# Inverting 64-token triangles on 32x32 tiles in a hybrid recurrent decoder step

## The chip, the cores and the metric

The kernel runs on one core of a Trainium2 chip. The metric is device microseconds of one execution. The core has five engines with instruction streams of their own: TensorE (PE; its weight loads are shown as PEld), VectorE (DVE), ScalarE (ACT), GpSimd (POOL) and SyncE (SP, which here only issues weight DMAs). They are kept in order by semaphores that the program writes out by hand.

## The reference

One inference step of a four-layer decoder trunk, for a prompt of 256 tokens and 8 sample sequences of 4 tokens each, all in fp32, model width 1024. Layers 0 and 3 mix tokens with RWKV-7, layer 1 with gated DeltaNet in chunks of 64, layer 2 with HGRN2. Each mixer is followed by a gated ConvFFN of width 2816, and each sub-layer has a norm before and after. What matters here is the DeltaNet chunk:

```python
L = jnp.where(strict, jnp.einsum('nbhik,nbhjk->nbhij', kb, k) * decay, 0.0)
eye = jnp.eye(C, dtype=jnp.float32)
Tinv = lax.linalg.triangular_solve(eye + L, jnp.broadcast_to(eye, L.shape),
                                   left_side=True, lower=True, unit_diagonal=True)
u = Tinv @ (v * beta[..., None])
wk = Tinv @ (kb * jnp.exp(gc)[..., None])
```

For each head and each chunk of 64 tokens, the inverse of a 64x64 unit lower triangle is needed. The reference runs RWKV-7 token by token; the kernel brings it to the same chunked form, so each RWKV layer also needs one inverse for each of 16 heads and four chunks. The reference's outputs are the two results, 256 and 32 rows of 1024, and the states of all layers.

## The kernel before

All activations lie with features on the 128 partitions, as eight tiles of 128 x 288 (256 prompt and 32 sample tokens). Weights come in slabs of 128 x 2048 through a ring of four. For the large products each fp32 slab is split into a rounded part (ScalarE, `w_hi`) and a rest (VectorE, `split_lo`), likewise each input, and `three` (L536) runs three rounded matmuls for one fp32 product.

**The inverses.** `invert64` (L684 on TensorE, L2733 on VectorE) handles two chunks at a time, so an RWKV layer calls it twice; DeltaNet has one call of its own (`gdn_invert`, L3050) for its four chunks of eight heads, two tiles' worth. A chunk tile `LT[g]` is 128 x 512: eight column blocks of 64, and in each block the upper and the lower 64 partitions hold one 64x64 triangle each. `TT` holds the inverse turned and `TF` the inverse, both start as identity plus the first off-diagonal, and `levels64` (L707, L2750) doubles the finished blocks in five levels, h = 2, 4, 8, 16, 32. At each level and for each of two tiles g:

- TensorE multiplies L by TF for every triangle, 16 matmuls of 64x64 (L722);
- VectorE masks the result with `low64[:, l]`, 128 x 512, into `EL` (L2755);
- TensorE multiplies that with `TT` and `TF`, 64x64 stationary with 32 moving columns, 16 matmuls for the update of TF (L734, not at the last level) and 16 for that of TT (L737);
- VectorE adds each to half the columns of TF and TT, 128 x 256 each (L2764, L2766).

Between these steps stand `unit(between)` calls. In the RWKV layers ("woven") they take the next piece of other work of the layer from a generator (`first_fill`, `second_fill`): sample states, products and turns for the chunk recurrences, and parts of the recurrence itself. The order in which TensorE, VectorE and ScalarE see these pieces is thus fixed when the program is built, and each engine goes through it in order.

**The FFN input.** `ffn` (L2583) first splits a weight slab, then scales all eight tiles by the norm (`pre_norm`, L2529), waits for the last, and then subtracts ScalarE's rounded copy from each of the eight (`x_split`), and splits the second slab. ScalarE makes those copies in its own order: after rstd come the rounded part of the second slab, two copies of the convolution history, and then the eight roundings. TensorE's first FFN product takes the tiles one by one as `x_split` counts up.

**The result.** At the end TensorE (L1719) waits for all eight tiles of X, turns 128-token blocks back to rows, four feature tiles into one PSUM bank, and ScalarE (L2480) copies two banks into one of two halves of `tm` and stores the block; the sample block waits until both prompt stores have landed, since it reuses a half.

**The masks.** POOL builds all constant masks at the start (L3484 to L3548), and then does the state work of the first layer.

Of the kernel before, what the change touches and what calls it, by code (L numbers as in the profile page):

```python
# [92 lines left out]
def build(nc, A, OUT):  # L93
    ctx = ExitStack()
    with ctx:
# [48 lines left out]
        low64 = sb("low64", [P, CH_LEVELS, CH])  # L144
        mask64 = sb("mask64", [P, 4, CH])
# [62 lines left out]
        EL = [heads64(ysb[:, i, :]) for i in range(2)]  # L208
# [248 lines left out]
        def _(pe):  # L457
# [249 lines left out]
            def levels64(tt_, names_, between, woven=False):  # L707

                kt = [0, 0]
                for l in range(1, CH_LEVELS):  # L710
                    h = 1 << l
                    ke = [0, 0]
                    for g in range(2):
# [13 lines left out]
                    for g in range(2):  # L727
                        b = 2 + g if woven else 4 + g
                        pe.wait_ge(drained["vector"], ke[g] + 1)
                        pe.wait_ge(*freed(b))  # L730
                        for c in range(KC):
                            if l < CH_LEVELS - 1:
                                for rows in HALF:
                                    nc.tensor.matmul(bk[b][rows, c * 32:c * 32 + 32].rearrange("p (b t) -> p b t", t=h),  # L734
                                                     tt_[g][rows, c, :], halves(EL[g][rows, c, :], h, 0), start=True, stop=True)
                            for rows in HALF:
                                mm = nc.tensor.matmul(bk[b][rows, 256 + c * 32:288 + c * 32].rearrange("p (b t) -> p b t", t=h),  # L737
                                                      EL[g][rows, c, :], halves(tt_[g][rows, c, :], h, 1), start=True, stop=True)
                            if woven and c == 3:
                                unit(between)  # L740
# [978 lines left out]
            pe.wait_ge(sem("x_ready"), after(pe, "x_ready", 2 * DEPTH * KC))  # L1719
            for blk, n in enumerate((P, P, NS)):  # L1720
                for q in range(2):
                    b = 2 * (blk % 2) + q
# [10 lines left out]
        def _(act):  # L1733
# [38 lines left out]
            def psb():  # L1772
                return bk[act_bank[n_taken["n"] - 1]]
# [704 lines left out]
            y = tm[:, :, :]  # L2478
            hear_conv_out()
            for blk, n in enumerate((P, P, NS)):  # L2480
                g = blk % 2
                if blk == 2:
                    act.wait_ge(sem("y_out"), 32)
                for q in range(2):
                    act.wait_ge(filled["scalar"], take())
                    fn(tm[0:n, g, q * 512:(q + 1) * 512], psb()[0:n, :], ACT.Copy).then_inc(drained["scalar"], 1)
                    act.wait_ge(drained["scalar"], n_taken["n"])
                dst = OUT["y_prompt"][0, blk * P:blk * P + n] if blk < 2 else OUT["y_sample"].rearrange("b t f -> (b t) f")
                act.dma_start(dst, tm[0:n, g, :]).then_inc(sem("y_out"), 16)

# [12 lines left out]
        def _(dve):  # L2503
# [229 lines left out]
            def invert64(r, between):  # L2733
                for g in range(2):
# [4 lines left out]
                    tt(TT[n], LT[g], over(mask64[:, 2, :], KC, CH)).then_inc(signal("vector_chain"), 1)  # L2739
                    dve.wait_ge(filled["vector"], take())  # L2740
# [1051 lines left out]
```

## Time and profile before

| | |
|---|---|
| three runs | 2284.8, 2292.86, 2296.56 us |
| profiled execution | 2283.04 us |
| its span, first to last instruction | 2281.3 us |
| mean granted TensorE clock | 0.939 of full speed |
| PE busy | 2055.3 us (90%), 23459 matmul records |
| DVE busy | 1483.9 us (65%), 2211 instructions |
| ACT busy | 974.1 us (43%) |
| POOL busy | 550.4 us (24%) |
| instruction queue q8 | 186 packets, 3.05 MB |

Busy time is the union of an engine's instructions. PE's busy time counts overlapping matmuls once, and the ends of matmuls are modelled. "x" numbers count instructions; an fp32 matmul leaves two records, a rounded one leaves one. In answers about idle time, `[0.75 <-issue]` says that the engine sat idle for 0.75 us and that nothing which the profile shows released it. At the start POOL's last mask instruction before its state work is at 49.46 us, its first copy of that work at 49.62, and TensorE turns what it copied at 65.58 us.

### The profile page before, as it was taken

The page shows a single profiled execution, that of the slowest core. Times are in us where ns is not written, and L with a number is a line of the kernel's source. Part 1 is how long each engine was busy: PE and PEld are TensorE (multiplying, and loading weights), DVE is VectorE, ACT ScalarE, POOL GpSimd, SP SyncE. Part 2 cuts the span into 40 slices and gives each one's busy share as a digit, 9 for nine tenths or more (in the row PEclk, how much of TensorE's full clock was granted, in tenths as well). Part 3 has the DMA queues.
Part 4 walks back from the last instruction along what each step waited for, and adds up shares of the span by engine and source line. Part 5 has one row for each costly group of instructions (what it writes and reads, how often), then busy time and mean ns, then how long its engine had stood idle before and what let it go on. Part 6 is the DMA issues. An engine that isn't in the chain of part 4 may idle for free.

```text
span 2281.3 us, 54685 instructions
## 1 busy us (share of the span) xinstructions
PE 2055.3 (90%) x23459; PEld 1891.9 (83%) x23459; DVE 1483.9 (65%) x2211; ACT 974.1 (43%) x1657; POOL 550.4 (24%) x934
## 2 busy tenths in 40 slices
PE   4999988999899787899989797999979899789997
PEld 3898867999778675799979776899958788679997
DVE  4785454896467556499645674898267655549963
ACT  3641134554456303455535434555345411345543
POOL 8000000453023211046201450365000200005520
PEclk9999998999989879899999888999979899989999
DMA  3430122555333323255535253354434101225542
GB/s 97 145 117 23 30 67 76 165 164 163 115 100 123 114 61 90 76 165 166 164 121 159 92 164 120 111 167 158 131 94 152 65 22 32 69 74 167 167 154 79
DMA packets 272112, 257.77 MB, mean 113 GB/s; under 512 B 30708, under 2 KB 267222, under 8 KB 271870
## 3 DMA queue, kind: packets, MB, share of 16 engines
q1 hardware_dynamic: 221472, 219.49, 30.0%
q10 hardware_dynamic: 45870, 20.44, 3.4%
q0 software_dynamic: 4528, 14.33, 2.3%
q8 instruction: 186, 3.05, 0.6%
q14 instruction: 56, 0.46, 0.1%
HBM read 235.69 MB, written 18.54 MB: 111 GB/s over the span
## 4 chain that ended last, share of the span: by engine, by line
PE 53%; DVE 6%; ACT 3%; issue 2%; ACTq 1%; POOL 0%; DMA 0%; DVEq 0%; POOLq 0%
PE wide L537 7%; PE wide L538 7%; PE wide L539 7%; PE bank L537 7%; PE bank L539 6%; PE bank L538 6%; DVE arena L2519 3%; PE wide L548 1%; PE wide L737 1%; DVE arena L2516 1%; PE wide L722 1%; PE wide L734 1%; ACT arena L1744 1%; PE bank L488 1%; PE wide L488 1%
## 5 line engine op out<-in xcount | busy, mean ns | idle before, releaser
L2519 DVE TENSOR_TENSOR w_lo<-ring,w_hi 128x2048 fp32r<-128x2048 f32 (+1 forms) x208 | 477.9, 2299 | 301.0 <-ACT w_hi L1744 298.1
L537 PE MATMUL wide<-arena_rounded,w_hi 128*128 128x288 f32 x1632 | 497.5, 305 | 51.6 <-DVE arena_rounded L2519 35.1
L537 PE MATMUL bank<-arena_rounded,w_hi 128*128 128x288 f32 x1632 | 491.2, 301 | 11.4 <-issue 11.4
L538 PE MATMUL wide<-arena_rounded,w_hi 128*128 128x288 f32 x1632 | 490.4, 300 | 0.0
L539 PE MATMUL wide<-arena_rounded,w_lo 128*128 128x288 f32 x1632 | 488.8, 300 | 0.0
L538 PE MATMUL bank<-arena_rounded,w_hi 128*128 128x288 f32 x1632 | 486.3, 298 | 0.0
L539 PE MATMUL bank<-arena_rounded,w_lo 128*128 128x288 f32 x1632 | 485.1, 297 | 0.0
L1744 ACT ACTIVATE w_hi<-ring 128x2048 fp32r<-128x2048 f32 (+1 forms) x208 | 391.6, 1884 | 141.1 <-PE bank L539 71.4
L537 PEld LDWEIGHTS wide<-arena_rounded,w_hi 128*128 128x128 f32 x1632 | 315.1, 193 | 64.9 <-issue 41.6
L537 PEld LDWEIGHTS bank<-arena_rounded,w_hi 128*128 128x128 f32 x1632 | 311.1, 191 | 12.8 <-issue 11.9
L2516 DVE SCALAR_TENSOR_TENSOR arena<-arena,pv 128x304 f32<-128x304 f32 (+2 forms) x512 | 303.3, 602 | 25.1 <-ACT arena L1744 9.6
L538 PEld LDWEIGHTS wide<-arena_rounded,w_hi 128*128 128x128 f32 x1632 | 315.7, 193 | 0.4
L539 PEld LDWEIGHTS wide<-arena_rounded,w_lo 128*128 128x128 f32 x1632 | 315.9, 194 | 0.0
L538 PEld LDWEIGHTS bank<-arena_rounded,w_hi 128*128 128x128 f32 x1632 | 311.4, 191 | 0.6
L539 PEld LDWEIGHTS bank<-arena_rounded,w_lo 128*128 128x128 f32 x1632 | 311.8, 191 | 0.0
L1744 ACT ACTIVATE arena<-wide 128x32 f32<-128x32 f32 (+4 forms) x347 | 109.8, 347 | 382.5 <-PE wide L539 210.3
L1744 ACT ACTIVATE arena<-bank 128x32 f32<-128x32 f32 (+4 forms) x292 | 84.4, 324 | 282.4 <-PE bank L539 146.2
L3592 POOL COPY arena<-arena 128x16 f32<-128x16 f32 (+1 forms) x200 | 157.8, 789 | 183.0 <-DVE arena L2516 169.4
L2519 DVE TENSOR_TENSOR arena<-arena 128x256 f32<-128x256 f32 (+6 forms) x326 | 176.2, 565 | 38.9 <-ACT arena L1744 24.8
L1744 ACT ACTIVATE arena<-arena 128x288 f32<-128x288 f32 (+6 forms) x327 | 169.1, 546 | 59.5 <-DVE arena L2516 37.5
L3601 POOL COPY arena<-arena 128x2 f32<-128x2 f32 (+1 forms) x200 | 92.0, 460 | 178.0 <-ACT arena L1744 171.8
L2516 DVE SCALAR_TENSOR_TENSOR arena<-arena,pv,rstd 128x288 f32<-128x288 f32 x128 | 61.9, 512 | 107.8 <-ACT rstd L1744 107.8
(486 smaller groups left out, 2698.8 us busy)
## 6 DMA issues: line engine op xcount, KB each, us to landing
ring<-in_ffn_w_up SPq DMA_DIRECT2D x88, 1024.0 KB, 5.1
ring<-in_ffn_w_down SPq DMA_DIRECT2D x32, 896.0 KB, 4.7
ring<-in_rwkv_w_rkv SPq DMA_DIRECT2D x24, 1024.0 KB, 5.3
ring<-in_ffn_w_down SPq DMA_DIRECT2D x16, 1024.0 KB, 5.1
ring<-in_gdn_w_in SPq DMA_DIRECT2D x16, 1024.0 KB, 5.7
ring<-in_hgrn_w_in SPq DMA_DIRECT2D x16, 1024.0 KB, 5.4
ring<-in_rwkv_w_o SPq DMA_DIRECT2D x8, 1024.0 KB, 5.1
sraw<-in_state_rwkv_wkv POOLq DMA_DIRECT2D x32, 128.0 KB, 3.1
```

The costliest lines, as they stand in the source:

```text
L488: mm = nc.tensor.matmul(bk[b][0:m, 0:T], w(k, q), rhs(k), start=(k == 0), stop=(k == nk - 1))
L537: nc.tensor.matmul(out, wh, xh, start=first, stop=False)
L538: nc.tensor.matmul(out, wh, xl, start=False, stop=False)
L539: return nc.tensor.matmul(out, wl, xh, start=False, stop=last)
L548: mm = nc.tensor.matmul(bk[b][:, 0:T], ones[:, :], src[:, c, :], start=(c == 0), stop=(c == KC - 1))
L722: mm = nc.tensor.matmul(bk[b][rows, c * 64:c * 64 + 64], LT[g][rows, c, :], TF[g][rows, c, :], start=True, stop=True)
L734: nc.tensor.matmul(bk[b][rows, c * 32:c * 32 + 32].rearrange("p (b t) -> p b t", t=h), tt_[g][rows, c, :], halves(EL[g][rows, c, :], h, 0) ...
L1744: return nc.scalar.activation(out, in_, f, bias=bias, scale=scale)
L2516: return V.scalar_tensor_tensor(out=out, in0=a, scalar=s, in1=b, op0=o0, op1=o1)
L2519: return V.tensor_tensor(out, a, b, op)
L3592: G.tensor_copy(s[:, :, 0:lead], hv[:, :, :, c]).then_inc(signal("hist_in"), 1)
L3601: G.tensor_copy(lv[:, 0, :, c], ext[:, NPR:NPR + lead])
```

## The change

Three things are edited.

1. Levels 1 to 4 of each inverse work on the two diagonal 32x32 blocks of each triangle alone, held compactly: `TF32` and `TT32` are 128 x 256, and each product is done by quarters of 32 partitions, four matmuls of 32x32 where two of 64x64 stood. The last level joins the two blocks: one product of the off-diagonal 32x32 with the inverse of one block, one with the other, and the identity to move the second block's inverse to its place. New masks are `low32`, `one32`, `upper32`. The start of an inverse is a function `small_inverses`, used by both kinds of layer.
2. The eight FFN input tiles are scaled and subtracted in one pipeline, the subtraction two tiles behind.
3. The result is turned and copied in two halves of the features: the first half of all three blocks when four tiles of X are ready, then the second; the three blocks have stages of their own, so no store is waited for.

```diff
             def levels64(tt_, names_, between, woven=False):       (TensorE)
...
+                quarters = [(i % 2, rows) for i, rows in enumerate(FOUR)]
+                    last = l == CH_LEVELS - 1
...
-                            for rows in HALF:
-                                mm = nc.tensor.matmul(bk[b][rows, c * 64:c * 64 + 64], LT[g][rows, c, :], TF[g][rows, c, :],
-                                                      start=True, stop=True)
+                            if last:
+                                for i in (0, 2):
+                                    mm = nc.tensor.matmul(bk[b][FOUR[i + 1], c * 32:c * 32 + 32], LT[g][FOUR[i], c, 32:64],
+                                                          TF32[g][FOUR[i], c, :], start=True, stop=True)
+                            else:
+                                for odd, rows in quarters:
+                                    mm = nc.tensor.matmul(bk[b][rows, c * 32:c * 32 + 32], LT[g][rows, c, 32 * odd:32 * odd + 32],
+                                                          TF32[g][rows, c, :], start=True, stop=True)
...
-                        b = 2 + g if woven else 4 + g
+                        b = 2 + g
...
+                        if last:
+                            for i in (1, 3):
+                                nc.tensor.matmul(bk[b][FOUR[i], 256:512].rearrange("p (c t) -> p c t", c=KC), ident[FOUR[i], FOUR[i]],
+                                                 TT32[g][FOUR[i], :, :], start=True, stop=True)
...
+                            if last:
+                                for i in (1, 3):
+                                    mm = nc.tensor.matmul(bk[b][FOUR[i - 1], 256 + c * 32:288 + c * 32], EL[g][FOUR[i], c, :],
+                                                          TT32[g][FOUR[i], c, :], start=True, stop=True)
+                            else:
+                                for odd, rows in quarters:
+                                    nc.tensor.matmul(bk[b][rows, 256 + c * 16:272 + c * 16].rearrange("p (b t) -> p b t", t=h),
+                                                     TT32[g][rows, c, :], halves(EL[g][rows, c, :], h, 0), start=True, stop=True)
+                                for odd, rows in quarters:
+                                    mm = nc.tensor.matmul(bk[b][rows, 384 + c * 16:400 + c * 16].rearrange("p (b t) -> p b t", t=h),
+                                                          EL[g][rows, c, :], halves(TT32[g][rows, c, :], h, 1), start=True, stop=True)
...
+            for q in range(2):                                     (TensorE, the result)
+                pe.wait_ge(sem("x_ready"), (2 * DEPTH - 1) * KC + 4 * (q + 1))
+                for blk, n in enumerate((P, P, NS)):
+                    b = 3 * q + blk
...
             def ffn(i):                                            (VectorE)
-                pre_norm("ffn_pre", i, "h_to_split")
-                for c in range(KC):
-                    dve.wait_ge(sem("x_hi"), after(dve, "x_hi"))
-                    tt(act3r("H")[:, c, :], H[:, c, :], act3r("A4")[:, c, :], ALU.subtract).then_inc(signal("x_split"), 1)
+                dve.wait_ge(sem("rstd_ready"), after(dve, "rstd_ready"))
+                for step in range(KC + 2):
+                    if step < KC:
+                        stt(H[:, step, :], X[:, step, :], pcol("ffn_pre", i, step), rstd[:, :]).then_inc(signal("h_to_split"), 1)
+                    if step >= 2:
+                        dve.wait_ge(sem("x_hi"), after(dve, "x_hi"))
+                        tt(act3r("H")[:, step - 2, :], H[:, step - 2, :], act3r("A4")[:, step - 2, :],
+                           ALU.subtract).then_inc(signal("x_split"), 1)
...
+            def small_inverses(g):                                 (VectorE)
+                def pieces(dst, other, src, mask):
+                    tt(dst, src[:, :, 0:32], over(mask[:, 0:32], KC, 32))
+                    return tt(other, src[:, :, 32:64], over(mask[:, 32:64], KC, 32))
+                pieces(TT32[g], EL[g], LT[g], mask64[:, 2, :]).then_inc(signal("vector_chain"), 1)
+                dve.wait_ge(filled["vector"], take())
+                pieces(TF32[g], EH[g], heads64(psb()), low64[:, 0, :]).then_inc(drained["vector"], 1)
...
+                tt(TT32[g], TT32[g], EL[g], ALU.add).then_inc(signal("vector_chain"), 1)
+                tt(TF32[g], TF32[g], EH[g], ALU.add).then_inc(signal("vector_chain"), 1)
+                tt(TT32[g], TT32[g], over(one32[:, :], KC, 32), ALU.add)
+                tt(TF32[g], TF32[g], over(one32[:, :], KC, 32), ALU.add).then_inc(signal("inverse_begun"), 1)
...
             def levels64(tt_, between, woven=False):               (VectorE)
-                        tt(EL[g], heads64(psb()), over(low64[:, l, :], KC, CH)).then_inc(drained["vector"], 1)
+                        if last:
+                            ins = V.tensor_copy(EL[g], x)
+                        else:
+                            ins = tt(EL[g], x, over(low32[:, l, :], KC, 32))
...
+                        if last:
+                            ts(tt_[g][:, :, 0:32], TT32[g], upper32[:, 0:1])
+                            ins = V.tensor_copy(tt_[g][:, :, 32:64], heads64(psb()[:, 256:512]))
...
+            for i, rows in enumerate(FOUR):                        (POOL)
+                odd = i % 2
+                copied(low32[rows, :, :], low64[rows, :, 32 * odd:32 * odd + 32])
+                copied(one32[rows, :], mask64[rows, 3, 32 * odd:32 * odd + 32])
+                G.memset(upper32[rows, :], 1.0 - odd).then_inc(signal("gpsimd_chain"), 1)
```

## Rows read from the trace of the kernel before

**Rows 1.** The page's chain that ended last, shares of the span by engine.

```profile
PE 53%; DVE 6%; ACT 3%; issue 2%; ACTq 1%; POOL 0%; DMA 0%; DVEq 0%; POOLq 0%
```

**Rows 2.** Stretches: window, us, busy time (and count) by engine, PEclk, DMA share, GB/s.

```profile
154.20:281.00 126.80, 120.96 (x3774) 106.36 (x3774) 69.76 (x130) 19.00 (x37) 8.17 (x12) 0.95 0.10 25
1812.60:1935.00 122.40, 116.38 (x3760) 103.20 (x3762) 67.92 (x126) 18.46 (x36) 8.18 (x12) 0.97 0.10 26
799.00:860.00 61.00, 53.96 (x1254) 47.76 (x1256) 30.31 (x62) 1.80 (x5) 9.39 (x5) 0.79 0.19 55
188.50:240.50 52.00, 48.46 (x1649) 45.12 (x1642) 25.55 (x48) 9.86 (x19) 5.45 (x8) 1.00 0.14 34
```

**Rows 3.** Timeline of TensorE, first inversion: start us, us, engine, line, operation, tiles, count.

```profile
156.28 1.02 PE L999 MATMUL wide<-arena 64*32 64x32 f32 x96
...
159.25 0.35 PE L1013 MATMUL bank<-arena 64*32 64x64 f32 x9
160.35 0.54 PE L1013 MATMUL bank<-arena 64*32 64x64 f32 x23 [0.75 <-issue]
160.82 1.15 PE L722 MATMUL wide<-arena 64*64 64x64 f32 x32
161.89 1.10 PE L1029 MATMUL bank<-ident,arena 64*32 64x64 f32 x64
163.29 0.31 PEld L722 LDWEIGHTS wide<-arena 64*64 64x64 f32 x8 [0.47 <-DVE arena L2519]
163.78 0.78 PEld L722 LDWEIGHTS wide<-arena 64*64 64x64 f32 x24 [0.18 <-issue]
...
165.47 0.28 PE L734 MATMUL wide<-ysb,arena 64*64 64x32 f32 x4
...
165.70 0.28 PE L734 MATMUL wide<-ysb,arena 64*64 64x32 f32 x4
...
167.40 0.24 PE L737 MATMUL wide<-arena,ysb 64*64 64x32 f32 x1 [0.34 <-issue]
```

**Rows 4.** DMA queues from 188.5 to 240.5 us: packets, MB, share of 16 engines.

```profile
q8 instruction: 13, 0.21, 1.6%
```

**Rows 5.** Groups by line and shape on VectorE, 154 to 281 us: busy, mean ns.

```profile
L2519 DVE TENSOR_TENSOR ysb<-wide,low 128x512 f32<-128x512 f32 x20 | 13.8, 691 | 10.8 <-PE wide L722 10.4
...
L2519 DVE TENSOR_TENSOR nu<-wide,mask 128x256 f32<-128x256 f32 x1 | 0.4, 414 | 0.0
```

**Rows 6.** Timelines of VectorE, ScalarE and TensorE at the second FFN's input.

```profile
954.47 3.52 DVE L2516 SCALAR_TENSOR_TENSOR arena<-arena,pv,rstd 128x288 f32<-128x288 f32 x8
958.02 3.08 DVE L2519 TENSOR_TENSOR arena_rounded<-arena,arena_rounded 128x288 fp32r<-128x288 f32 x8
961.03 2.28 DVE L2519 TENSOR_TENSOR w_lo<-ring,w_hi 128x2048 fp32r<-128x2048 f32 x1
...
957.26 2.77 ACT L1744 ACTIVATE arena_rounded<-arena 128x288 fp32r<-128x288 f32 x8
967.35 0.47 ACT L1744 ACTIVATE arena<-wide 128x256 f32<-128x256 f32 x2 [7.32 <-PE wide L539]
...
958.63 0.58 PE L537 MATMUL wide<-arena_rounded,w_hi 128*128 128x288 f32 x1 [4.60 <-DVE arena_rounded L2519]
```

**Rows 7.** Timelines of TensorE and ScalarE at the end.

```profile
2270.64 1.97 PE L564 MATMUL bank<-ident,arena 128*128 128x128 f32 x8 [6.45 <-DVE arena L2519]
...
2277.70 1.21 ACT L1744 ACTIVATE tm<-bank 32x512 f32<-32x512 f32 x2 [2.69 <-DMA out_y_prompt<-tm]
2278.94 0.34 ACTq L2489 DMA_DIRECT2D out_y_sample<-tm  x1
```

**Rows 8.** A stretch as in rows 2, and TensorE's timeline near 282 us.

```profile
170.00:175.00 5.00, 5.00 (x44) 3.07 (x42) 2.05 (x4) 0.00 (x0) 0.00 (x0) 0.50 0.01 3
...
282.03 0.42 PE L956 MATMUL wide<-ring 64*64 64x64 f32 x4
282.24 0.42 PE L959 MATMUL wide<-tm,ring 64*64 64x64 f32 x4
```

More of the change, by code:

```diff
@@ L144, in build @@
         low64 = sb("low64", [P, CH_LEVELS, CH])
+        low32 = sb("low32", [P, CH_LEVELS, 32])
+        one32 = sb("one32", [P, 32])
+        upper32 = sb("upper32", [P, 1])
         mask64 = sb("mask64", [P, 4, CH])
@@ L207, in build @@
         NRB = [heads64(work[:, 3072 + i * 512:3584 + i * 512]) for i in range(2)]
-        EL = [heads64(ysb[:, i, :]) for i in range(2)]
+        EL = [heads64(ysb[:, i, 0:256]) for i in range(2)]
+        EH = [heads64(ysb[:, i, 256:512]) for i in range(2)]
+        TF32 = [heads64(Z[:, 1024 + i * 512:1280 + i * 512]) for i in range(2)]
+        TT32 = [heads64(Z[:, 1280 + i * 512:1536 + i * 512]) for i in range(2)]
         tmf = tm[:, :, :].rearrange("p a b -> p (a b)")
@@ L1717, in _ @@
             ffn(3)
[L1719 to L1722, printed above, removed]
+            for q in range(2):
+                pe.wait_ge(sem("x_ready"), (2 * DEPTH - 1) * KC + 4 * (q + 1))
+                for blk, n in enumerate((P, P, NS)):
+                    b = 3 * q + blk
                     pe.wait_ge(*freed(b))
@@ L2477, in _ @@
             ffn(3)
-            y = tm[:, :, :]
             hear_conv_out()
[L2480 to L2484, printed above, removed]
+            hear_state_out()
+            stages = (tm[:, 0, :], tm[:, 1, :], sout)
+            rows_out = (OUT["y_prompt"][0][0:P], OUT["y_prompt"][0][P:2 * P], OUT["y_sample"].rearrange("b t f -> (b t) f"))
+            for q in range(2):
+                for blk, n in enumerate((P, P, NS)):
                     act.wait_ge(filled["scalar"], take())
-                    fn(tm[0:n, g, q * 512:(q + 1) * 512], psb()[0:n, :], ACT.Copy).then_inc(drained["scalar"], 1)
+                    fn(stages[blk][0:n, q * 512:(q + 1) * 512], psb()[0:n, :], ACT.Copy).then_inc(drained["scalar"], 1)
                     act.wait_ge(drained["scalar"], n_taken["n"])
-                dst = OUT["y_prompt"][0, blk * P:blk * P + n] if blk < 2 else OUT["y_sample"].rearrange("b t f -> (b t) f")
-                act.dma_start(dst, tm[0:n, g, :]).then_inc(sem("y_out"), 16)
+                    if q:
+                        act.dma_start(rows_out[blk], stages[blk][0:n, :]).then_inc(sem("y_out"), 16)
             act.wait_ge(sem("y_out"), 48)
@@ L3062, in gdn_invert @@
                 for g in range(2):
-                    tt(TT[g], LT[g], over(mask64[:, 2, :], KC, CH)).then_inc(signal("vector_chain"), 1)
-                    dve.wait_ge(filled["vector"], take())
-                    tt(TF[g], heads64(psb()), over(low64[:, 0, :], KC, CH)).then_inc(drained["vector"], 1)
-                    dve.wait_ge(sem("vector_chain"), told["vector_chain"])
-                    tt(TT[g], TT[g], over(mask64[:, 3, :], KC, CH), ALU.add)
-                    dve.wait_ge(drained["vector"], n_taken["n"])
-                    tt(TF[g], TF[g], over(mask64[:, 3, :], KC, CH), ALU.add).then_inc(signal("inverse_begun"), 1)
-                    dve.wait_ge(sem("inverse_begun"), told["inverse_begun"])
+                    small_inverses(g)
                     next(between, None)
@@ L3546, in _ @@
             pool.wait_ge(sem("gpsimd_chain"), told["gpsimd_chain"])
+            for i, rows in enumerate(FOUR):
+                odd = i % 2
+                copied(low32[rows, :, :], low64[rows, :, 32 * odd:32 * odd + 32])
+                copied(one32[rows, :], mask64[rows, 3, 32 * odd:32 * odd + 32])
+                G.memset(upper32[rows, :], 1.0 - odd).then_inc(signal("gpsimd_chain"), 1)
+                pool.wait_ge(sem("gpsimd_chain"), told["gpsimd_chain"])
             G.memset(mark_cell[:, :], 1.0).then_inc(signal("masks_ready"), 1)
```

37 lines of the change are left out of this document (16 added, 21 removed).

## The prediction, made before the changed kernel was run

> **What bounds the kernel now.** I read the chain of waits first. TensorE holds 53% of it, and most of that is FFN products that the change leaves alone [rows 1]. The change lives in five inversions of 64x64 triangular tiles: two in each RWKV layer, one in the DeltaNet layer. The view by stretches sizes those: 126.8 us with 3774 matmul records, 122.4 us with 3762, and 61.0 us with 1256 [rows 2] (the weight-load count, where the two differ). An fp32 `nc.tensor.matmul` leaves two records here, each a weight load and a matmul; I call that a pair. In the RWKV stretches TensorE is in order and busy 95% of the time, with fill work between the levels, so it looks as if fewer array cycles would shorten them.
>
> The timeline says otherwise. At 160.35 a group stops after 9 pairs and goes on 0.75 us later, waiting for "issue", that is for nothing the profile shows. The same happens inside a level product (8 pairs, then 24 at 163.78) and again at 167.40 [rows 3]. Nothing in the program stands inside those groups. Count from the first stop to the second: 23 + 32 + 64 + 8 = 127 pairs. Between 188.5 and 240.5 TensorE ran about 1649 pairs, and the instruction queue moved 13 packets, 0.21 MB [rows 2, 4]: 127 pairs a packet, 16 KB each, so 64 bytes for each of 254 instructions. The stops are block boundaries of the instruction stream. From stop end to stop end takes 3.43 us, then 3.62 us [rows 3]; over the 13 packets it is 4.0 us. In the first of these blocks the work itself would have fitted in less, so in dense stretches TensorE runs as fast as blocks arrive: about 127 pairs every 3.4 to 4.0 us, some 28 ns a pair, whatever a pair computes.
>
> A sentence on a page, which the rest can do without: the Trainium skill, "Runtime: NRT & Kernel Launch", section "Instruction fetch mechanics", says that the sequencer refills in 16 KiB blocks of 256 instructions and that this is mostly hidden behind execution. The trace agrees on the size and disagrees on the hiding (0.75 us at one boundary). What the rule would give is the first rival.
>
> **The change, part by part.**
>
> *Levels 1 to 4.* Each product of 64x64 becomes two of 32x32, four quarters at a time. Per chunk and level the first product goes from 32 pairs to 64, the update from 64 to 128. Level 5: the first product keeps 32, the update goes from 32 to 36 (two identity products more). A chunk had 5x32 + 4x64 + 32 = 448 pairs and gets 4x64 + 32 + 4x128 + 36 = 836, which is 388 more. An inversion has two chunks: +776. RWKV layer: +1552; DeltaNet: +776; the program: +3880 pairs, 30.6 blocks.
>
> On the array this is cheaper. A 64x64 product group of 32 pairs takes 1.07 us to the next start, an update eight pairs in 0.23 us, 96 pairs on 64x32 tiles 1.02 us, 10.6 ns each [rows 3]. At 11 ns for a 32x32 pair the product costs 0.70 instead of 1.07, the update 1.41 instead of 1.84. If array time were the bound, an inversion would save 8x(0.37+0.43) plus little at level 5, 6.8 us, 34 us in all.
>
> By blocks it costs. First RWKV layer: (3774+1552)/127 = 41.9 blocks against 29.7. Before, 126.8/29.7 = 4.27 us a block: a floor near 3.6 us (107 us) and 20 us above it, in blocks with long 128x512 products, engine waits and a slow stretch. After, 41.9 x 3.6 = 151 us and what is left of the 20. Faster level work lets such blocks sink to the floor, so I keep about a third: 158 us, +31. Second RWKV layer: 41.8 blocks, 150 us, a third of 15.8 us: 156, +33. Bounds: every block at 3.43 with nothing above (144, +17 and +21), every block at 4.0 (168, +41 and +45). DeltaNet: 61.0 us for 9.9 blocks, 6.2 each, so blocks do not bind there now; waits between TensorE and VectorE at a partly lower clock do. After, 16.0 blocks x 3.6 = 58 us, so the floor comes up to today's time. Bounds: 16.0 x 3.43 = 55 (-6), and all added 6.1 blocks on top (+22). I take +5, near the floor, as level work itself gets shorter.
>
> *VectorE in the levels.* A mask over 512 columns takes 0.69 us, over 256 0.41 [rows 5]; a level's mask drops from the one to the other. The start has eight operations of 256 columns (3.3 us) for four of 512 (2.7 us), 0.6 us more for each of ten chunks, and the last level one more. In RWKV fill work and block waits cover that; in DeltaNet it can show for 1 us, inside my +5. Behind these waits on VectorE stand the masks of the fill, which the same blocks already hold back.
>
> *Banks.* In DeltaNet the update now reuses the bank of the first product. It waits for VectorE's reading of that bank anyway: nothing.
>
> *FFN input.* Today eight scalings run from 954.47, eight subtractions from 958.02. The new order starts the first subtraction after three scalings, but it needs ScalarE's rounded copy, and ScalarE's eight copies start only at 957.26, behind a weight split and the history [rows 6]. First subtraction at about 957.7 instead of 958.02: 0.3 us. Then scalings and subtractions share VectorE, and the eighth subtraction ends near 963 instead of 961.1, so the next weight split ends near 965 instead of 963.3. TensorE starts the first slab at 958.63, 0.6 us after that subtraction began, and its result is drained from 967.35 [rows 6], so the second slab is not wanted before 967. So -0.3 us for each of four FFNs, -1 us; bounds: 0, and +1 us each if TensorE got through the first slab so fast that VectorE's slower supply held it.
>
> *Result by halves.* Today the transposes start at 2270.64 after the last tile; the sample block waits 2.69 us for an output DMA, is copied until 2278.91, and its store is issued at 2278.94, 2.36 us before the span's end [rows 7]. After, three banks are turned and copied under the post norm. Behind the last tile stand three turns of some 0.9 us, copies beside them, the last ending near 2274.2, and 2.4 us of store: 2276.6, so -5 us. If the stores queue behind each other, -3.
>
> *Masks on POOL.* Twelve small operations, some 4 us, before its copy at 49.62. TensorE takes that copy's result at 65.58 (both are under time and profile), so over 10 us are in hand. VectorE wants the masks later still. Nothing; without the cover, up to 4 us.
>
> A second page speaks against the change: the Trainium skill, "TensorEngine Tiling (Array Packing)", section "Performance Considerations", puts about 60 cycles of overhead on each matmul and advises against tiling a dimension that is already small. By 25 ns (60 cycles at 2.4 GHz, an estimate from that page) 3880 pairs would add 97 us. The 10.6 ns pairs above [rows 3] show that this does not hold for pairs on different tiles.
>
> **Sum.** +31 + 33 + 5 - 1 - 5 = +63 us. The profiled execution took 2283.04 us, 1.7 us of it outside the span: 2346. It lies 9.8 us under the median of the three runs and below all three of them, so I add half of that gap in round figures: 2350 us.
>
> **Rivals.**
>
> 1. *The array is the bound and blocks arrive in time* (faster). Deciding point: whether a block arrives in under some 2.5 us when TensorE eats it faster. Then 34 us and the 6 us of the other edits come off: 2243. For it: TensorE 95% busy, the small level tiles. Against: the burst of 96 pairs at 10.6 ns was followed by a 0.75 us stop, not by more bursts [rows 3]. This is what the page on instruction fetch gives. Chance 0.14.
>
> 2. *Blocks come somewhat sooner than 3.4 us.* At 3.1 us the RWKV stretches take 130 us each, +3 and +7, DeltaNet -4, the rest -6: about 2283, and part of the way 2300. For it: the cycle was shorter after the denser block (3.43) than after the next (3.62). Against: no two stops here are closer. Chance 0.10, half of it within 0.5% of today.
>
> 3. *The clock falls.* It stood at 0.50 from 170 to 175 us and near 282 [rows 8], after stretches of little tiles, and there 64x64 pairs take 53 ns (four in 0.21 us) instead of 29. With smaller tiles and longer stops this could hold through the inversions: fill of 1982 pairs at 53 ns and 3344 level pairs at 22 ns are 179 us a layer, about 22 above my 157, and some 8 in DeltaNet: 2400. Chance 0.12.
>
> **How the numbers follow.** My forecast has 0.64. Its own range from the bounds is 2309 (+17 +21 -6 -6) to 2386 (+41 +45 +22 -5). The range given, 2285 to 2400, takes in most of rival 2 and the near half of rival 3; it leaves out rival 1 and the far half of rival 3, 0.2. About 0.5% (11 us) is what a measurement of this kernel tells from no change. Faster: 0.14 and a little of rival 2: 0.16. Within: 0.06. Slower: 0.78.
>
> **What would show it.** Right: 3880 pairs more; about 30 packets more in the instruction queue; in the RWKV stretches some 42 packets, 3.4 to 3.9 us apart, stops of 1 to 2.5 us on "issue" inside groups, 127 pairs apart; TensorE's busy share there well under 95%, VectorE's idle time longer before the level masks; the last store issued about 4 us behind the last tile of the post norm. Wrong: stretches of 115 us without stops (rival 1), packets 3 us apart (rival 2), or a granted clock near 0.5 through the inversions (rival 3). If the FFN's first product starts earlier by over 1 us, I misread what ScalarE holds back.

## The result and the profile after

The changed kernel takes 2375.4 us (median of four, 2364.81 to 2386.48) where the kernel before takes 2293.2 (2284.8 to 2296.56): a ratio of 1.0381, 95% interval 1.0344 to 1.0417. It is slower, by 82 us in the medians; 2350 had been forecast, with 2285 to 2400 as the range. The profiled execution took 2375.03 us, 92.0 more than the profiled one before.

The page of the kernel after: instruction count, TensorE's busy time, the instruction queue, and the chain's shares (as in [rows 1]).

```profile
span 2373.3 us, 62503 instructions
...
PE 2095.3 (88%) x27339; PEld 1912.8 (81%) x27339; DVE 1459.3 (61%) x2261; ACT 975.7 (41%) x1657; POOL 551.9 (23%) x946
...
q8 instruction: 216, 3.54, 0.6%
...
PE 53%; DVE 5%; issue 3%; ACT 2%; ACTq 1%; POOL 0%; DVEq 0%; POOLq 0%
```

TensorE has 27339 pairs, 3880 more, and the instruction queue 216 packets, 30 more, both as worked out. VectorE is busy 24.6 us less. "Issue" has gone from 2% to 3% of the chain.

The three stretches of [rows 2], between the same two pairs of the program as there: window, us, busy time (count) by engine, PEclk, DMA share, GB/s. (The start of the first is TensorE's pair with the same number, its end the one 1552 pairs further on, and so on.)

```profile
164.07:327.83 163.76, 134.31 (x5326) 113.06 (x5326) 61.58 (x150) 19.06 (x38) 8.17 (x12) 0.81 0.08 20
1859.06:2028.26 169.20, 143.90 (x5314) 120.31 (x5315) 59.91 (x146) 18.44 (x36) 8.19 (x12) 0.74 0.08 20
843.80:911.65 67.85, 48.32 (x2030) 41.16 (x2032) 24.85 (x67) 1.79 (x5) 9.39 (x5) 0.62 0.16 47
```

126.8, 122.4 and 61.0 us have become 163.8, 169.2 and 67.9: +37.0, +46.8 and +6.9, or 90.6 of the 92 us. TensorE's busy share fell from 95% to 82% and 85% in the RWKV stretches, and the granted clock with it, but its busy time there rose, from 121.0 to 134.3 and from 116.4 to 143.9 us. TensorE's time split by what ran, counted from one start to the next, in us before and after:

| stretch | level products | other products (the fill), the same pairs | standing still |
|---|---|---|---|
| RWKV, first | 55.2, then 47.6 | 65.6, then 86.5 | 5.3, then 29.0 |
| RWKV, second | 53.7, then 50.9 | 62.8, then 93.0 | 5.8, then 25.3 |
| DeltaNet | 35.7, then 26.1 | 18.2, then 22.2 | 6.7, then 19.4 |

The level products got cheaper on the array, by 20 us in all. What rose is the time without work, by 56 us, all of it on "issue", and the time of the other products, by 55 us. These ran at the lower clock and, in the first stretch, with 114 changes of tile size on TensorE instead of 49.

TensorE's timeline in the first inversion (as in [rows 3]), and the instruction queue's traffic in the whole first stretch (as in [rows 4]):

```profile
173.73 0.54 PE L1050 MATMUL bank<-ident,arena 64*32 64x64 f32 x24 [1.91 <-issue]
174.20 0.75 PE L735 MATMUL wide<-arena 32*32 32x32 f32 x64
174.88 0.65 PE L1050 MATMUL wide<-ident,arena 64*32 64x64 f32 x32
175.46 0.29 PE L755 MATMUL wide<-ysb,arena 32*32 32x16 f32 x7
177.38 0.18 PE L755 MATMUL wide<-ysb,arena 32*32 32x16 f32 x1 [1.62 <-issue]
...
180.99 0.23 PE L755 MATMUL wide<-ysb,arena 32*32 32x16 f32 x1 [1.71 <-issue]
```

```profile
q8 instruction: 41, 0.67, 1.7%
```

From the stop that ends at 173.73 to the one that ends at 177.38 TensorE runs 24 + 64 + 32 + 7 = 127 pairs in 3.65 us, and it stands still for 1.62 of them; the next block takes 3.61 us with 1.71 of standing. Both stops fall between two pairs of the same update on the same line, where the program has no wait. Before, such stops were 0.2 to 0.8 us long [rows 3]. 41 packets in 163.8 us are one for 4.0 us. The clock moves little of that. From one packet to the next it is on average 3.85 us in the first stretch and 3.83 in the second where the clock was full, 3.84 and 4.22 where it was at half, and 4.24 and 4.35 where it changed in between. No two lie closer than 3.3 us.

VectorE's level masks (as in [rows 5]: busy time, mean ns, idle time before them):

```profile
L2538 DVE TENSOR_TENSOR ysb<-wide,low 128x256 f32<-128x256 f32 x19 | 8.0, 422 | 18.0 <-PE wide L735 17.9
```

A mask fell from 691 to 422 ns, and the time VectorE waits for TensorE ahead of it rose from 10.8 to 18.0 us: VectorE gave time back and had no use for it.

The second FFN's input (as in [rows 6]), and the end (as in [rows 7]), from timelines of VectorE, TensorE and ScalarE:

```profile
1005.61 1.38 DVE L2535 SCALAR_TENSOR_TENSOR arena<-arena,pv,rstd 128x288 f32<-128x288 f32 x3
1008.87 0.46 DVE L2538 TENSOR_TENSOR arena_rounded<-arena,arena_rounded 128x288 fp32r<-128x288 f32 x1 [1.89 <-ACT arena_rounded L1765]
1009.48 0.58 PE L543 MATMUL wide<-arena_rounded,w_hi 128*128 128x288 f32 x1 [4.31 <-DVE arena_rounded L2538]
1013.99 2.29 DVE L2538 TENSOR_TENSOR w_lo<-ring,w_hi 128x2048 fp32r<-128x2048 f32 x1
...
2366.52 2.82 PE L570 MATMUL wide<-ident,arena 128*128 128x128 f32 x12 [1.33 <-DVE arena L2538]
2369.81 0.59 ACT L1765 ACTIVATE sout<-wide 32x512 f32<-32x512 f32 x1 [0.45 <-ACT tm L1765]
2370.43 0.34 ACTq L2509 DMA_DIRECT2D out_y_sample<-sout  x1
```

Counted from the first scaling, TensorE starts 3.87 us on instead of 4.16, the 0.3 us of the forecast, and behind the third scaling VectorE stands for 1.89 us and waits for ScalarE's rounded copy, as forecast. At the end the last store is issued 3.91 us behind the first turn of the last tiles instead of 8.30, and lands 0.5 us slower: the end is 3.9 us shorter.

One thing was not forecast: the first layer's opening large products end 9.8 us later, at 159.6 instead of 149.7, and start 8.8 later. In the stretch ahead of them TensorE was busy throughout, and its granted clock was 0.56:

```profile
59.00:74.40 15.40, 15.40 (x36) 10.30 (x35) 6.67 (x20) 6.11 (x13) 0.00 (x0) 0.56 0.40 109
```

In the profile before, the same stretch ended at 65.5, and the clock in its last 6.5 us was 1.00:

```profile
59.00:65.50 6.50, 6.50 (x27) 4.33 (x26) 4.40 (x14) 3.77 (x8) 0.00 (x0) 1.00 0.43 137
```

That is not the change's. The same products end at 148.1 in a kernel below that has the change's masks on POOL (half count), and the kernel without them that ran twice (FFN and result) ends them at 150.0 in one profile and at 158.5 in the other. What kept the clock down there is not shown. Without these 9.8 us the two profiled executions differ by 82.2 us, as the medians do.

### The profile page after: what moved, and what is told of

It reads as the page before. It is cut to its first block, busy times and chain, and to the rows that moved or that the text cites. A ratio compares the mean times of both kernels' runs of the same rounds, so it can differ in the third digit from the quotient of the medians.

```text
span 2373.3 us, 62503 instructions
## 1 busy us (share of the span) xinstructions
PE 2095.3 (88%) x27339; PEld 1912.8 (81%) x27339; DVE 1459.3 (61%) x2261; ACT 975.7 (41%) x1657; POOL 551.9 (23%) x946
## 4 chain that ended last, share of the span: by engine, by line
PE 53%; DVE 5%; issue 3%; ACT 2%; ACTq 1%; POOL 0%; DVEq 0%; POOLq 0%
PE wide L543 7%; PE bank L543 6%; PE wide L545 6%; PE wide L544 6%; PE bank L544 6%; PE bank L545 6%; DVE arena L2538 2%; PE wide L554 2%; DVE arena L2535 1%; PE wide L755 1%; ACT arena L1765 1%; PE wide L758 1%; PE wide L735 1%; PE wide L494 1%; PE bank L494 1%
## 5 line engine op out<-in xcount | busy, mean ns | idle before, releaser
L2538 DVE TENSOR_TENSOR w_lo<-ring,w_hi 128x2048 fp32r<-128x2048 f32 (+1 forms) x208 | 473.1, 2276 | 304.8 <-ACT w_hi L1765 302.0
```

What stands on the lines that cost most here:

```text
L2538: return V.tensor_tensor(out, a, b, op)
```

## The experiments

My theory was that of the prediction: the inversions are fed by blocks of 256 instructions, and the loss goes with the number of pairs. Against it stood the array's own time, VectorE's steps, the edits to FFN and result, and the clock. Ratios are to the kernel before on the same chip, with 95% intervals; an estimate in us from one takes 2290.

**The other two edits alone.** The kernel before with the new FFN pipeline and the result by halves:

```
+ for step in range(KC + 2):        # scale tile `step`, subtract tile `step - 2`
...
+ for q in range(2):                # halves of the features outermost
+     for blk, n in enumerate((P, P, NS)):
+         b = 3 * q + blk
```

> The kernel before with two parts of the change only: the FFN tiles multiplied and split in one pipeline, and the result turned by halves. The inverses are as before. By the sum of the prediction these give -1 and -5 us: about 2287 against 2293 of the kernel before, the end some 4 to 5 us shorter and each FFN input 0.3 us. If the loss of the change came from these parts (the longer wait of VectorE behind each tile, ScalarE's copies at the end), the time would be above 2300. If they do nothing, 2293.

Measured: 0.9936 (0.9911 to 0.996), 15 us less. The edited places gave what was forecast, 0.3 us at each FFN input and 3.9 us at the end, so 10 us more than these account for were missing. I ran it again, with more runs of both kernels:

> The same kernel as in the first experiment, beside the inverses alone. Its profile shows 5.1 us less at the places that were edited (four times 0.3 us at the FFN inputs, 3.9 us at the end), its median 15 us less. If only the edited places count: 0.997 to 0.998 of before, some 5 us. If the rest of the 15 us is real too: 0.993 to 0.994 again.

Measured: 0.9985 (0.9968 to 1.0002), 3 us less. The 15 us did not come back; what the edited places give did. The loss isn't here. Of the versions that leave nothing out this is the only one below the kernel before; by the repeat, by no more than can be told from no change.

**The inverses alone.**

```
- tt(EL[g], heads64(psb()), over(low64[:, l, :], KC, CH)).then_inc(drained["vector"], 1)
+ x = heads64(psb()[:, 0:256])
...
+     ins = tt(EL[g], x, over(low32[:, l, :], KC, 32))
... (all of levels64 and small_inverses as in the change; FFN and result as before)
```

> The kernel before with the new inverses alone: FFN and result as before. Theory of the instruction blocks: all of the loss, 30 blocks at 3.4 us less the 5 us that VectorE's and the array's smaller steps gave at equal counts, so +95 us (1.038 to 1.046 of before), and the FFN and result edits of the first experiment account for the rest down to the kernel after. If the parts were not additive (the FFN pipeline making the clock or the loads late once the inversions are longer), the inverses alone would stay at or below the 1.038 of the whole change.

Measured: 1.0468 (1.0441 to 1.0496), +107 us, a little above the window. All of the loss is here. With the other edits (0.9936 and 0.9985) the two parts should make 1.040 to 1.045, and the whole change measured 1.038 in its own set of runs. In this kernel's profile the first stretch takes 170.9 us for the same pairs, 7.1 more than in the change, at a clock of 0.76 instead of 0.81; the three stretches together take 10.9 more. Why the parts come to 5 to 16 us more than the whole stays open.

**Fewer pairs.** The kernel after, with so many level products left out in levels 2 to 4 that it has about as many pairs as the kernel before; its inverses are therefore not complete. E products are those whose result goes into `EL`, T products the updates of TF and TT.

```
- else:                                 # E products, levels 1 to 4
+ elif l == 1 or c >= 4:
...
- else:                                 # T products
+ elif l == 1 or c >= 6:
```

> The kernel after with fewer of its small products: in the doubling levels 2 to 4 of the inverses the E products of only four of the eight column blocks are made and the T products of only two; the rest is left out. That is 452 pairs per chunk instead of 836, where the kernel before has 448. VectorE's steps, the tile size, the turning of the waits and the FFN and result edits are the change's. Theory of the instruction blocks: the loss goes with the pairs, 2285 to 2295 (the kernel before, less about 5 us for FFN and result). Theory of the clock (small tiles lower it, and the lower clock costs what is lost): the inversions stay at a low clock, and 20 us or more of the loss of 82 stay, 2310 to 2330. Theory of VectorE's smaller steps: most of the loss stays, 2350 or more.

Measured: 0.9919 (0.9893 to 0.9944). Its three stretches, as those of the kernel after:

```profile
164.34:282.50 118.16, 104.10 (x3791) 85.45 (x3791) 61.04 (x148) 18.98 (x38) 8.17 (x12) 0.88 0.11 26
1805.29:1932.56 127.27, 109.47 (x3777) 89.73 (x3778) 60.07 (x145) 18.40 (x36) 8.19 (x12) 0.84 0.10 25
799.75:853.14 53.39, 39.53 (x1263) 32.50 (x1265) 26.09 (x67) 1.80 (x5) 9.39 (x5) 0.65 0.21 59
```

With VectorE's steps, the tile sizes and the waits of the change, but as many pairs as before, the whole loss is gone. And cheap pairs gain little: TensorE's busy time in the first stretch is 17 us less than before, the stretch only 9 us shorter, the second even 5 longer. In the three stretches together the level products take 70.5 us of TensorE instead of 144.6, and only 11 of these 74 us come off: it stands still for 28 us more, and the other products take 36 us more, at a clock below that of before (0.95, 0.97, 0.79).

**Half of that.** T products for four of the eight column blocks, all E products:

> The kernel after with half of what the kernel with equal counts left out: in levels 2 to 4 all E products are made, and the T products of four of the eight column blocks; the rest is left out. That is 644 pairs per chunk, between 452 and 836. Theory of the instruction blocks: time is a straight line in the pairs. From 452 pairs (0.9919 of before) to 836 (1.0381) the loss is 104 us for 30 blocks, 3.4 us each; half of it gives 1.015 of before, about 2323 (2310 to 2335). Theory that a threshold is crossed (a prefetch that holds up to some number of pairs and then fails): near either end, 2275 to 2290 or above 2355.

Measured: 1.0162 (1.012 to 1.0205); halfway between 0.9919 and 1.0381 is 1.0150. By these three points the loss is a straight line in the pairs. Over the 3840 pairs between the ends it is 0.0462 x 2290 = 106 us, for 30.2 blocks 3.5 us each. The slope alone does not tell blocks from array time, since each pair left out also takes its work along: of the 102 us between the three stretches of the two ends 54 are level products, 28 standing still and 19 other products.

**More pairs, everything else as before.**

```
+ if l < CH_LEVELS - 1:                 # ahead of the real products of the same bank
+     for i, rows in enumerate(FOUR):
+         nc.tensor.matmul(bk[b][rows, c * 32:c * 32 + 32], LT[g][rows, c, 32 * (i % 2):...],
+                          LT[g][rows, c, 0:32], start=True, stop=True)
```

> The kernel before, its 64x64 products and VectorE's work unchanged, with 768 idle 32x32 pairs per inversion (the change adds 776) whose results the real products overwrite. Theory of the instruction blocks: 768 pairs are three blocks per chunk of 256 pairs more each inversion, 30 in the whole program, at 2.8 us or more each: about +85 us, some +35 per RWKV layer and +7 in the DeltaNet, that is 2360 to 2390. Theory that the array's own time decides (a 32x32 pair takes some 11 ns in the kernel after where it isn't stopped): 768 x 11 ns = 8 us per inversion, +42 us, 2335. Theory that VectorE's smaller steps and the waits between PE and VectorE make the change slow: these are as in the kernel before, so nothing, 2290 to 2300.

Measured: 1.0654 (1.0619 to 1.0688), +149 us, far more than any theory said. TensorE's timeline shows why:

```profile
181.17 0.33 PE L739 MATMUL wide<-arena 32*32 32x32 f32 x8
181.44 0.42 PE L743 MATMUL wide<-ysb,arena 64*64 64x32 f32 x4
181.67 0.41 PE L746 MATMUL wide<-arena,ysb 64*64 64x32 f32 x4
182.00 0.33 PE L739 MATMUL wide<-arena 32*32 32x32 f32 x8
```

The round from 181.17 to 182.00 holds 16 pairs in 0.83 us, and "issue" stands nowhere. In this kernel's first RWKV layer the interval between the weight loads on the two sides of a change of tile size is 145 ns from 32x32 to 64x64 and 176 ns back (medians), 275 times in all: 44 us a layer. I had put the idle pairs between the real ones and so measured that. The run says nothing about blocks; the next one has the idle pairs in one group ahead of each product's real ones.

> The kernel before with the same 768 idle 32x32 pairs per inversion as in the padded kernel, but all of a product's idle pairs stand ahead of its real ones, so that the tile size changes twice a product instead of twice a column block. In the padded kernel each change cost 145 ns (32 to 64) or 176 ns (64 to 32), some 250 of them in an RWKV layer. Theory of the instruction blocks: 192 pairs per level and chunk are 1.5 blocks at 3.55 us (the block cycle of the first burst), 5.3 us, where the kernel before has 96 pairs of 29.8 ns, 2.9 us; 40 such levels and chunks, so about +95 us, 2370 to 2400. Theory of the array: per level and chunk 96 pairs of 7 ns and four changes of some 160 ns more, 1.3 us, 40 times, so +50 us, 2330 to 2350. If the changes of tile size are not what made the padded kernel so slow: 2440 as there.

Measured: 1.047 (1.0428 to 1.0511), or 2391 us: the block theory's window, well above the array's. Its stretches:

```profile
161.52:329.04 167.52, 148.57 (x5311) 128.85 (x5311) 69.83 (x130) 19.06 (x38) 8.16 (x12) 0.93 0.08 20
1870.94:2042.83 171.89, 154.73 (x5297) 135.56 (x5299) 68.26 (x126) 18.45 (x36) 8.19 (x12) 0.87 0.08 19
847.41:919.79 72.38, 61.47 (x2023) 54.64 (x2025) 29.80 (x61) 1.80 (x5) 8.53 (x5) 0.83 0.16 45
```

167.5, 171.9 and 72.4 us against the change's 163.8, 169.2 and 67.9, with VectorE's old 512-column steps, 64x64 tiles for all real products, and a clock of 0.93 instead of 0.81 in the first. What it has in common with the change is the pairs. Part of its excess is still the array: in the first stretch the level products, the idle ones among them, take 22 us more than before and TensorE stands still for 14 us more. So neither the size nor the likeness to the change is a proof by itself. The blocks show in the packets: where the clock was full they lie 3.74 and 3.75 us apart on average in the two RWKV stretches, against 3.85 and 3.83 in the change.

**A busier array.**

```
+ nc.tensor.matmul(bk[b], ones[:, :], low[:, 0:4, :].rearrange("p l t -> p (l t)"), start=True, stop=True)
```

> The kernel after with one idle 128x512 product (2 pairs) into the bank ahead of every E and T product, 20 per inversion, overwritten by the real one: 40 pairs per inversion more and a busier array. Theory of the instruction blocks alone: 200 pairs are 1.6 blocks, 5 us, and the idle products fall into the time in which the array waits for blocks anyway: 0 to +20 us against after, 2375 to 2395. Theory that the lower granted clock in the inversions costs a share of the loss by itself: the granted clock of the RWKV layers rises from 0.85 and 0.79 to above 0.9 and the time falls by 10 to 30 us, 2345 to 2365.

Measured: 1.0526 (1.0488 to 1.0565), 33 us more than the change: a miss for both theories.

```profile
162.77:336.05 173.28, 159.66 (x5407) 110.48 (x5407) 62.18 (x150) 19.07 (x38) 8.16 (x12) 0.96 0.08 19
1878.31:2057.32 179.01, 161.86 (x5393) 112.80 (x5395) 62.09 (x150) 18.44 (x36) 8.18 (x12) 0.95 0.08 19
```

The clock went up as wanted, from 0.81 and 0.74 to 0.96 and 0.95, and each stretch got 10 us longer, not shorter. That does not show the lower clock to be free: the idle products take 44 us of TensorE in each of these stretches, the rest of its work takes 18 and 26 us less than in the change, and it stands still for 16 and 8 us less. That all idle products would hide in the stops was too simple, and what a higher clock would give without them the run does not show.

**Blocks by themselves.** 1280 fp32 products ahead of the first layer, of each of three sizes:

```
+ for i in range(1280):
+     nc.tensor.matmul(bk[7][FOUR[i % 4], 0:32], ones[FOUR[i % 4], 0:32], ident[FOUR[i % 4], 0:32], ...)
+ for i in range(1280):                 # the same on 64x64 halves, then on 128x128
```

> The kernel before with three bursts ahead of the first RWKV layer, 1280 fp32 matmuls each (2560 pairs, about 20 blocks of instructions): of 32x32 quarters, of 64x64 halves, and of whole 128x128 tiles. Theory of the instruction blocks: 20 blocks at 3.4 to 3.8 us, so 68 to 76 us for the first and for the second burst alike, each with stops of 1 to 2 us at its block edges, while the third is bound by the array itself and has no stops. Theory of the array: the first burst takes 2560 x 11 ns = 28 us, less than half of the second. With all three the program would be some 300 us longer.

Busy time, mean ns, and idle time before the instructions:

```profile
L1713 PE MATMUL wide<-ident,ones 64*64 64x64 f32 x2560 | 76.5, 220 | 0.0
L1711 PE MATMUL wide<-ident,ones 32*32 32x32 f32 x2560 | 37.0, 231 | 33.6 <-issue 33.6
```

The small products take 37.0 + 33.6 = 70.6 us, 20 blocks of 3.5 us, and stand on "issue" for half of it. The 64x64 ones need 76.5 us of the array, 29.9 ns a pair, and never stop. The program took 2721 us, 430 more than before where some 300 had been expected: the 128x128 products alone took 286. So blocks were the bound for 32x32 pairs, and for 64x64 pairs the array was, by 8%. The prediction had read the 28 ns a pair of the kernel before as blocks alone.

Does that depend on the clock, and what do changes of tile size cost? The second set begins with 128x128 products, so that the small ones start at full clock:

> The kernel before with three other bursts ahead of the first RWKV layer: 640 fp32 products of whole 128x128 tiles (to bring the clock up), then 1280 of 32x32 quarters (2560 pairs, 20 blocks), then 160 times four 32x32 quarters and four 64x64 halves in turn (2560 pairs, 320 changes of tile size). Theory of the instruction blocks: the second burst takes 20 x 3.55 = 71 us again and its block cycle is the same while the granted clock is 1.0 and after it has fallen to 0.5. If the block cycle goes with the clock: it starts well below 3 us and grows. Theory of the tile size: the third burst takes 320 x 160 ns for the changes and 320 x 8 x about 20 ns between, some 90 us or more, and has no stops for blocks.

```profile
174.87 1.28 PE L1713 MATMUL wide<-ident,ones 32*32 32x32 f32 x128 [2.11 <-issue]
178.32 1.93 PE L1713 MATMUL wide<-ident,ones 32*32 32x32 f32 x128 [2.18 <-issue]
181.77 1.93 PE L1713 MATMUL wide<-ident,ones 32*32 32x32 f32 x128 [1.52 <-issue]
185.78 1.93 PE L1713 MATMUL wide<-ident,ones 32*32 32x32 f32 x128 [2.07 <-issue]
...
241.62 0.33 PE L1716 MATMUL wide<-ident,ones 32*32 32x32 f32 x8
241.88 0.48 PE L1718 MATMUL wide<-ident,ones 64*64 64x64 f32 x4
242.14 0.42 PE L1720 MATMUL wide<-ident,ones 64*64 64x64 f32 x4
242.50 0.33 PE L1716 MATMUL wide<-ident,ones 32*32 32x32 f32 x8
```

The clock by stretches of the same run:

```profile
171.00:177.50 6.50, 3.03 (x315) 2.81 (x315) 0.00 (x0) 0.00 (x0) 0.00 (x0) 1.00 0.02 5
177.70:240.60 62.90, 33.64 (x2237) 31.30 (x2240) 0.00 (x0) 0.00 (x0) 0.00 (x0) 0.50 0.02 4
241.00:381.00 140.00, 140.00 (x2551) 111.06 (x2548) 0.00 (x0) 0.00 (x0) 0.00 (x0) 0.50 0.01 2
```

It fell from 1.00 to 0.50 at 177.6 us. The 128 pairs of a block took 1.28 us before and 1.93 after. From stop end to stop end it is 3.45 us at the full clock (one block here and one in the first set) and 3.45 to 4.00, 3.6 on average, at half: for pairs this short the stop takes up nearly all that the work leaves. The queue's packet for the next block starts 1.0 to 1.6 us after a block is entered (18 blocks), and that block can be used 2.3 to 2.7 us later, whether 77 or 128 pairs had run by then. The third set took 140 us, 0.88 us for a round of 16 pairs and two changes; expected were 90 or more. Its clock stayed at 0.50 throughout, with TensorE busy all the time and no stop.

**Does a long block pay for short ones?**

```
+ for n in range(12):
+     # 128 products of 32x32 quarters, then 128 of 128x128
```

> The kernel before with one more kind of burst ahead of the first RWKV layer: twelve times 128 fp32 products of 32x32 quarters (256 pairs, two blocks, 1.9 us of array work at full clock) and 128 of whole 128x128 tiles (256 pairs, two blocks, 28.6 us). It asks whether a long block pays for the short ones behind it. Theory that blocks are fetched several ahead, so that only the mean counts: 48 blocks in 366 us, 7.6 us a block, no stops. Theory that only the next block is fetched, some 1.1 us after one is entered, so that each block costs the longer of its own work and about 3.5 us: one or two stops of up to 2.5 us in every run of small products, 390 to 410 us.

```profile
98.20 1.77 PE L1712 MATMUL wide<-ident,ones 32*32 32x32 f32 x186
102.48 1.00 PE L1712 MATMUL wide<-ident,ones 32*32 32x32 f32 x70 [2.50 <-issue]
103.40 30.19 PE L1714 MATMUL wide<-ident,ones 128*128 128x128 f32 x256
```

The same by groups (busy time, mean ns, idle time before):

```profile
L1714 PE MATMUL wide<-ident,ones 128*128 128x128 f32 x3072 | 360.0, 282 | 0.0
L1712 PE MATMUL wide<-ident,ones 32*32 32x32 f32 x3072 | 32.9, 198 | 27.9 <-issue 27.9
```

Twelve runs of small products, one stop of 2.0 to 2.6 us in each, 27.9 us of idle time in all, though each run but the first follows some 30 us of large ones. One block is fetched ahead and no more. The whole took 419 us, 9 above the window, since the large products took 360.0 / 12 = 30.0 us a run instead of 28.6.

## Why the forecast was right, and which term was too small

- **The bound** was read rightly where it decides. The array's price for the level products is not what the change pays: it fell by 8, 3 and 10 us in the three stretches, and the kernel got slower (rival 1 falls). TensorE's busy time as a whole rose in the RWKV stretches, because the other products slowed down. The Trainium skill, "Runtime: NRT & Kernel Launch", section "Instruction fetch mechanics", says that the sequencer fetches the next 16 KiB block while it executes the current one, and that crossing a boundary is mostly hidden. The first half is what the alternating burst shows. The second holds for 64x64 pairs (no stops in 76.5 us) and not for 32x32 ones (33.6 us of stops in 70.6).
- **The pairs.** +3880, and 30 packets. Exact.
- **The floor of 3.6 us a block.** From stop end to stop end the bursts give 3.45 at the full clock and 3.6 on average at half; in the kernel after no packet comes sooner than 3.3. Rival 2 (3.1 us) falls.
- **RWKV layers, +31 and +33: measured +37.0 and +46.8.** This is the term that was mis-sized. At 3.6 us, 41.9 and 41.8 blocks are 151 and 150 us, and of the 20 and 16 us that lay above the floor I kept a third, on the ground that blocks above it would sink. Measured, 13 and 19 us remain. What the runs put in place of that step: a block costs the longer of its own work and some 3.5 us, and with one block fetched ahead a long one gives nothing to a short one. By that rule blocks with long products or waits stay as long as they were, and the added pairs make new blocks at the full floor; I argue that from the bursts and have not followed it block by block. Some of the difference is the clock, which this term left out (see below). The first layer stays under its upper bound (+41), the second lies 2 us above its own (+45).
- **DeltaNet, +5: +6.9.** With equal pairs the stretch falls to 53.4, so the last 6 blocks cost 14.5 us, 2.4 each. That is less than the floor, so not all of them showed.
- **FFN, -1, and result, -5:** -0.3 at each of the four inputs, counted from the first scaling, and -3.9. The split of the second slab starts 8.4 us after the first scaling, where some 8.5 were forecast, and nothing waited for it.
- **POOL's masks, nothing:** so it is; the 9.8 us at the start come and go without them.
- **The clock, rival 3.** It fell, as that rival said, to 0.81, 0.74 and 0.62, though not to near 0.5 throughout, and the fill slowed as it said: its pairs take 43.6 and 47.2 ns on average instead of 33.1 and 31.9. The clock is not all of that, since near the full clock (busier array) they still take 37.8 and 39.0. Most of it does not show, because a slower block only stops for less: in the first stretch packets come as fast at half the clock as at the full one. In the second they don't. The clock then costs, by an estimate, 3 us in the first stretch and 10 in the second (17 packet intervals there at half the clock and 7 where it changed, each by what it is above 3.83), and the forecast had put it at nothing. What the change would take at the full clock, with nothing added, no run shows.

In sum the stretches give +90.6 instead of +69; with the end and the FFNs 85.5, near the 82 of the medians and the 87 of the ratio. The profiled execution has 9.8 us from its start on top, and 3.4 us less in all other places together. Forecast were +63 on the profiled execution, put at 2350 and not 2346 for the median. That these 4 us went the right way is luck: the kernel after has its median where its profile is.

## What to carry over

Count instructions before cycles when TensorE's instructions are shorter than 14 ns each (3.5 us for 256): halving its tiles then doubles the count and gains next to nothing, and each block costs the longer of its work and the fetch, block by block. When stops appear, look at the granted clock too: here the same fill products took a third and a half longer in the two RWKV layers, and a part of that showed. Look for stops on "issue" inside a group, a fixed number of instructions apart; a busy share of 95% can hide that the stream is as close to the bound as the array. And keep tile sizes in long runs: each change from 32x32 to 64x64 or back took 145 to 176 ns.

## What the runs showed of the hardware that I had not expected

A change of TensorE's tile size takes 145 and 176 ns from weight load to weight load at a granted clock of 0.9, as long as 5 to 6 of the 64x64 pairs. The cost was in no row of before. A TensorE that is busy all the time can stand at the lower of its two levels (0.50, 1.2 GHz): 140 us of alternating tile sizes did, while 64x64 pairs alone rose from it to 1.00. And two intervals of one kernel that do not meet: 0.9936 (0.9911 to 0.996) on one chip, 0.9985 (0.9968 to 1.0002) on another, so that a difference of half a per cent needs the edited places of the trace beside it.
